# Hybrid decoder layer on eight cores: repeated waits left out, and a new order of the calls in every tile

**Profile.** The page is one execution under the profiler, slowest core; times in us unless marked ns, Lnnn a source line. Parts: engine busy times, 40 slices in busy tenths (PEclk is TensorE's granted clock), DMA queues, the critical chain, the costliest instruction groups (busy, mean ns, idle before and its releaser), DMA issues.

```text
span 954.8 us, 26769 instructions; the slowest of 8 cores (946.4 to 954.8 us)
## 1 busy us (share of the span) xinstructions
PE 878.7 (92%) x7116; PEld 621.8 (65%) x7116; DVE 737.7 (77%) x1396; ACT 791.2 (83%) x1562; POOL 437.7 (46%) x833
## 2 busy tenths in 40 slices
PE   5567889999999999999999999999999999999996
PEld 2345657667686767767676766767676776767662
DVE  3475648878888888888888888888878788886874
ACT  2357678898988889898988889898888989889992
POOL 5122335535345544525455544525545453642562
PEclk9989989999999999999999999999999999999998
DMA  9999952151503224260714314150423316042213
GB/s 180 206 170 209 161 106 73 35 140 34 139 25 117 68 59 114 35 151 13 150 36 111 74 37 137 35 150 12 121 65 88 86 36 149 25 83 68 63 34 122
DMA packets 95264, 88.75 MB, mean 93 GB/s; under 512 B 74129, under 2 KB 74641, under 8 KB 95121
## 3 DMA queue, kind: packets, MB, share of 16 engines
q1 hardware_dynamic: 87152, 71.52, 28.8%
q0 software_dynamic: 7824, 15.47, 10.5%
q10 hardware_dynamic: 146, 0.05, 0.0%
HBM read 67.88 MB, written 16.78 MB: 89 GB/s over the span
## 4 chain that ended last, share of the span: by engine, by line
PE 61%; issue 10%; POOL 8%; ACT 8%; DVE 6%; DMA 5%; POOLq 1%; DVEq 0%; ACTq 0%; SPq 0%
PE pb L262 20%; PE pb L391 11%; PE pb L403 11%; PE pb L247 8%; DMA PT<-P 3%; ACT P L849 2%; POOL UB L1697 2%; POOL sgl L1712 2%; POOL HST L1710 2%; PE pb L380 1%; POOL LM L1704 1%; DVE LU L1219 1%; PE pb L369 1%; POOL sbf L1729 1%; PE pb L442 1%
## 5 line engine op out<-in xcount | busy, mean ns | idle before, releaser
L262 PE MATMUL pb<-ht,W 128*128 128x256 bf16 x3072 | 366.1, 275 | 7.6 <-ACT sgl L783 2.6
L262 PEld LDWEIGHTS pb<-ht,W 128*128 128x128 bf16 x3072 | 296.3, 98 | 54.6 <-issue 18.4
L1219 DVE SCALAR_TENSOR_TENSOR LU<-pb,PV,LU 128x256 f32<-128x256 f32 x384 | 169.1, 477 | 35.2 <-ACT LU L741 21.4
L1697 POOL CAST UB<-LU 128x256 bf16<-128x256 f32 x128 | 64.5, 506 | 245.1 <-DVE LU L1219 244.5
L247 PE MATMUL pb<-ht,W 128*128 128x259 bf16 x1024 | 137.4, 280 | 1.3 <-DVE ht L1156 0.9
L1704 POOL TENSOR_TENSOR LM<-LM,IU 128x256 f32<-128x256 f32 x128 | 87.9, 692 | 95.5 <-ACT LM L775 95.2
L1241 DVE TENSOR_TENSOR_SCAN LM<-LA,HST,LM 128x256 f32<-128x256 f32 x128 | 111.4, 880 | 23.7 <-POOL LM L1704 23.7
L391 PE MATMUL pb<-W,sgl 128*128 128x512 bf16 x512 | 120.6, 379 | 5.3 <-POOL sgl L1712 5.1
L403 PE MATMUL pb<-W,sgx 128*128 128x512 bf16 x512 | 120.8, 379 | 0.1
L247 PEld LDWEIGHTS pb<-ht,W 128*128 128x128 bf16 x1024 | 98.9, 99 | 27.8 <-issue 4.4
L741 ACT ACTIVATE LU<-pb,PV 128x256 f32<-128x256 f32 x128 | 71.4, 558 | 27.7 <-PE pb L247 25.9
(11 more groups left out here) (136 smaller groups left out, 1542.0 us busy)
## 6 DMA issues: line engine op xcount, KB each, us to landing
xl<-x SPq DMA_DIRECT2D x64, 512.0 KB, 5.8
out<-xl SPq DMA_DIRECT2D x31, 512.0 KB, 2.8
W<-w POOLq DMA_DIRECT2D x12, 1024.0 KB, 33.3
WKV<-wkv POOLq DMA_DIRECT2D x2, 1024.0 KB, 56.6
W2G<-w SPq DMA_DIRECT2D x2, 1024.0 KB, 15.1
MX<-mem SPq DMA_DIRECT2D x2, 512.0 KB, 12.7
WAI<-wai POOLq DMA_DIRECT2D x1, 512.0 KB, 16.0
PT<-P SPq DMA_TRANSPOSE x32, 3.2
```

The lines of the kernel that those rows point to most:

```text
L262: m = e.matmul(out=PB[b][:, off + i * T:off + (i + 1) * T], lhsT=W1[:, piece, dc, (c0 + i) * 128:(c0 + i + 1) * 128], rhs=HT[t % 2][:, dc, ...
L1219: m = e.scalar_tensor_tensor(out=LU[:, n % 4, :], in0=PB[b][:, kk:kk + T], scalar=pv(PV_CONVW + 4 * c + kk), in1=LU[:, n % 4, :], op0=ALU. ...
L1697: e.tensor_copy(out=UB[:, n % 4, :], in_=LU[:, n % 4, :]).then_inc(p_ub, 1)
```

**Starting point.**

| | before |
|---|---|
| device time, median of 3 runs | 957.36 us |
| the profiled execution's own time | 956.32 us |
| its span on the slowest core (core 7) | 954.8 us |
| PE busy | 878.7 us (92%) |
| ACT, DVE, POOL busy | 791.2, 737.7, 437.7 us |
| PE busy in 0 to 150 us | 17.21 + 14.37 + 23.52 + 24.52 + 26.96 = 106.6 us |
| PE busy in 150 to 865 us | 697.0 us of 715 |
| PE busy in 920 us to the end | 23.57 us |
| DMA share of the slices, first 120 us | 0.97 to 1.07 |
| `lg` (line 256) idle behind POOL's cast, whole run | 25.8 us |

**Reference program.**

```python
h = rms_norm(x, norm_g[l])
proj = h @ w_in[l]                                   # 1024 -> 4624
u_lru, q_gla, k_gla, v_gla, g_lr, q_xa, gate = jnp.split(proj, split_points, axis=-1)
u = causal_depthwise_conv(u_lru, conv_w[l], conv_b[l])
y_lru = rg_lru(u, ...)                               # 8 heads of 128, linear recurrence over time
y_gla = gla(q_gla, k_gla, v_gla, g_lr, ...)          # 4 heads, chunks of 64
mem_n = rms_norm(mem, mem_norm_g[l])
y_xa = memory_cross_attention(q_xa, mem_n, w_mem_kv[l])   # 256 memory tokens
y = jnp.concatenate([y_lru, y_gla, y_xa], axis=-1) * jax.nn.silu(gate)
x = x + y @ w_out[l]
return rms_norm(x, final_norm_g)
```

**Patch.** Two things. First, a wait for a count that the same queue has already seen is left out: TensorE, VectorE and GpSimd get a helper `first(...)` that is true only for the first call with a key, and the repeated waits on weights, on the normalised input, on gates and on state counts hang on it. Second, the calls of all five engines' lists, the queue of DMA issues included, stand in a new order, in the first tiles, in the loop and in the last tiles. The arithmetic of each call is the same. Two PSUM details go with the order: all six broadcast matmuls `gb` now use the ring of four, and a call whose place moved takes another bank of its ring. GpSimd's weight loads stand between its compute calls rather than ahead of them.

```diff
+            waited = set()
+            def first(*what):
+                if what in waited:
+                    return False
+                waited.add(what)
+                return True
             def w1(p):
-                e.wait_ge(ld_w1[p], 16)
+                if first("w1", p):
+                    e.wait_ge(ld_w1[p], 16)
             def ht_ready(t):
+                if not first("ht", t):
+                    return
...
# TensorE, first calls
-            for gi in range(6):
-                b = begin(("gb", gi), RA if gi < 4 else RT)
...
+            gb(0)
+            gb(1)
+            gb(2)
+            gb(3)
             tr(0, 0)
+            gb(4)
+            gb(5)
             tr(0, 1)
+            u(0, 1)
+            glr(0)
             u(0, 0)
...
# TensorE, the loop, first half (before)
-    lg(t-1,3) outb(t-2,0,1) lg(t-1,4) outa(t-2,1,0) lg(t-1,5) q(t-1) outa(t-2,1,1) pvm(t-2,1)
-    u(t-1,6) outb(t-2,1,0) sc(t-1,0,1) outb(t-2,1,1) u(t-1,7) kv(t-1) g(t-1,7) g(t-1,5)
-    lg(t-1,6) g(t-1,6) att(t-1,0) g(t-1,2) glr(t) g(t-1,3) g(t-1,4) lg(t-1,7) att(t-1,1)
# (after)
+    q(t-1) pvm(t-2,1) sc(t-1,0,1) lg(t-1,5) u(t-1,7) outa(t-2,1,0) outb(t-2,1,0) g(t-1,7)
+    kv(t-1) att(t-1,0) g(t-1,3) outa(t-2,1,1) glr(t) att(t-1,1) outb(t-2,1,1) g(t-1,4)
+    g(t-1,5) g(t-1,2) lg(t-1,6) lg(t-1,7) g(t-1,6) sc(t-1,1,0)
...
# GpSimd, first calls
             w1l(1)
-            rs0(0)
-            rs0(1)
             w1l(7)
             cstl()
+            rs0(0)
+            w1l(6)
+            rs0(1)
+            halo(1)
             w1l(2)
-            w1l(6)
-            w1l(8)
-            wkvl(0)
-            wkvl(1)
-            w1l(4)
-            w1l(3)
-            w1l(5)
+            rsa(1)
             cast(0, 0)
             cast(0, 1)
...
+            w1l(8)
```

More of the change, by code:

```diff
@@ L241, in u @@
                 last_ht[t] = ("u", t, c)
-                if t:
+                if t and first("halo", t):
                     e.wait_ge(p_halo, t)
@@ L304, in glr @@
                 last_ht[t] = ("glr", t)
-                e.wait_ge(ld_wgl, 16)
+                if first("wgl"):
+                    e.wait_ge(ld_wgl, 16)
                 ht_ready(t)
@@ L323, in att @@
                 b = begin(("att", t, j), RB, (d_atm, NSUB * t + j + 1))
-                e.wait_ge(d_qz, t + 1)
-                e.wait_ge(d_kd, t + 1)
+                if first("qk", t):
+                    e.wait_ge(d_qz, t + 1)
+                    e.wait_ge(d_kd, t + 1)
                 for h in range(4):
@@ L333, in kv @@
                 for j in range(NSUB):
-                    e.wait_ge(*released("v", t, j))
+                    if first("v", t, j):
+                        e.wait_ge(*released("v", t, j))
                     for h in range(4):
@@ L364, in sc @@
                 b = begin(("sc", t, j, hp), RB)
-                e.wait_ge(*released("xq", t, hp))
+                if first("xq", t, hp):
+                    e.wait_ge(*released("xq", t, hp))
                 if t == 0:
@@ L385, in outa @@
                 for fc in range(8):
-                    if fc == 0:
+                    if fc == 0 and first("lru", t):
                         e.wait_ge(y_lru, 8 * (t + 1))
-                    if fc % 4 == 0:
+                    if fc % 4 == 0 and first("w2", fc // 4):
                         e.wait_ge(ld_w2[fc // 4], 16)
@@ L395, in outb @@
                 for fc in range(8, 16):
-                    if fc == 8:
+                    if fc == 8 and first("gla", t, j):
                         e.wait_ge(y_gla, NSUB * t + j + 1)
-                        e.wait_ge(d_w2g, 2)
-                    if fc == 12:
+                        if first("w2g"):
+                            e.wait_ge(d_w2g, 2)
+                    if fc == 12 and first("xa", t, j):
                         e.wait_ge(y_xa, NSUB * t + j + 1)
-                        e.wait_ge(ld_w2[2], 16)
+                        if first("w2", 2):
+                            e.wait_ge(ld_w2[2], 16)
                     sg, i = gate_buf(t, fc)
@@ L407, in tr @@
                 b = begin(("tr", t, j), RT, (d_ht if j else a_ht, t + 1))
+                if t == 0 and j == 0:
+                    e.wait_ge(d_idn, 1)
+                    e.wait_ge(p_init, 1)
                 e.wait_ge(d_xn, NSUB * t + j + 1)
@@ L411, in tr, with gb @@
                 m.then_inc(full[b], 1)
+            def gb(gi):
+                b = begin(("gb", gi), RA)
+                if gi == 0:
+                    e.wait_ge(ld_rows, 16)
+                    e.wait_ge(p_onf, 1)
+                e.matmul(out=PB[b][:, :], lhsT=ONF[:, :], rhs=RW[:, gi * 512:(gi + 1) * 512], start=True, stop=True).then_inc(full[b], 1)
             def mtr(mc):
@@ L461, in pe_program @@
+            k(0)
+            lg(0, 4)
+            tr(1, 1)
             u(0, 6)
[L462 to L465, removed]
             lg(0, 5)
-            v(0, 0)
             mtr(0)
             g(0, 1)
+            u(0, 7)
+            g(0, 0)
+            u(1, 0)
+            xq(0, 1)
+            u(1, 1)
+            v(0, 1)
+            q(0)
+            mtr(1)
+            glr(1)
             lg(0, 6)
-            u(0, 7)
-            v(0, 1)
+            v(0, 0)
@@ L490, in pe_program @@
             sc(0, 0, 1)
-            sc(0, 1, 0)
[L492 to L499, removed]
+            v(1, 0)
+            lo(1)
+            att(0, 1)
+            o(0, 0)
+            g(0, 5)
+            ones(0, 0)
+            g(0, 6)
+            g(0, 4)
+            lg(1, 1)
+            sc(0, 1, 0)
+            xq(1, 0)
+            xq(1, 1)
             g(0, 2)
-            u(1, 3)
@@ L518, in pe_program @@
             sc(1, 0, 0)
[L519 removed]
             outb(0, 0, 0)
+            outb(0, 0, 1)
+            lg(1, 4)
             for t in range(T0, NT - 1):
[L522 to L606, removed]
+                q(t - 1)
+                pvm(t - 2, 1)
+                sc(t - 1, 0, 1)
+                lg(t - 1, 5)
+                u(t - 1, 7)
+                outa(t - 2, 1, 0)
+                outb(t - 2, 1, 0)
+                g(t - 1, 7)
+                kv(t - 1)
+                att(t - 1, 0)
+                g(t - 1, 3)
+                outa(t - 2, 1, 1)
+                glr(t)
+                att(t - 1, 1)
@@ new lines, in pe_program @@
+                outb(t - 2, 1, 1)
+                g(t - 1, 4)
+                g(t - 1, 5)
+                g(t - 1, 2)
+                lg(t - 1, 6)
+                lg(t - 1, 7)
+                g(t - 1, 6)
+                sc(t - 1, 1, 0)
+                xq(t, 0)
+                u(t, 0)
+                u(t, 1)
+                o(t - 1, 0)
+                u(t, 2)
+                sc(t - 1, 1, 1)
+                v(t, 0)
+                ones(t - 1, 0)
+                g(t, 0)
+                g(t, 1)
@@ new lines, in pe_program @@
+                lg(t, 0)
+                lo(t)
+                v(t, 1)
+                lg(t, 1)
+                pvm(t - 1, 0)
+                o(t - 1, 1)
+                u(t, 3)
+                lg(t, 2)
+                xq(t, 1)
+                u(t, 4)
+                k(t)
+                u(t, 5)
+                ones(t - 1, 1)
+                outa(t - 1, 0, 0)
+                sc(t, 0, 0)
+                outa(t - 1, 0, 1)
+                outb(t - 1, 0, 0)
+                lg(t, 3)
@@ L607, in pe_program @@
+                outb(t - 1, 0, 1)
+                u(t, 6)
+                lg(t, 4)
             q(14)
             sc(14, 0, 1)
+            lg(14, 5)
+            pvm(13, 1)
             outa(13, 1, 0)
+            u(14, 7)
             kv(14)
-            lg(14, 4)
             outb(13, 1, 0)
+            outa(13, 1, 1)
+            att(14, 0)
+            att(14, 1)
+            outb(13, 1, 1)
+            g(14, 5)
+            g(14, 3)
             g(14, 7)
-            u(14, 7)
-            lg(14, 5)
@@ L747, in th @@
                 e.wait_ge(*filled("lg", t, c))
-                if np_ >= NLA:
+                if np_ >= NLA and n % 2 == 0:
                     e.wait_ge(d_scan, 2 * (np_ - NLA + 1))
@@ L779, in silu @@
                 e.wait_ge(*filled("g", t, p))
-                if t >= 2:
+                if t >= 2 and t not in gates:
+                    gates.add(t)
                     e.wait_ge(*filled("out", t - 2, NSUB - 1, 1))
@@ L903, in act_program @@
+            eqk(0)
+            ea(0, 1)
+            tap0(0, 7)
+            em(0, 1)
+            silu(0, 0)
+            sqa(2, 1)
             tap0(1, 0)
             tap0(1, 1)
+            xc(0, 1)
+            el(0, 1)
+            ex(0, 1)
+            glrc(1)
+            th(0, 6)
+            silu(1, 0)
+            th(0, 7)
             ea(0, 2)
-            el(0, 1)
-            th(0, 7)
             em(0, 2)
             ea(0, 3)
+            tap0(1, 2)
             el(0, 2)
-            enx(1)
@@ L1036, in act_program @@
-            gln(13, 1)
-            gex(13, 1)
-            eqk(14)
```

(272 more changed lines are left out.)

830 lines of the change are left out of this document (290 added, 540 removed).

**Predicted.** The prediction took TensorE to set the time from about 150 us on, with transfers bounding much of the start. It summed 957.4 - 6 (loop) - 4 (start) - 0.4 (tail) = 947 us, range 931 to 962 us.

**Effect.** Change in run time: -3.6%.

The changed kernel takes 922.4 us against 957.4 us, a ratio of 0.964 with a 95% interval of [0.9617, 0.9663]: 35 us less. The spans of the eight cores went from 946.4 to 954.8 us down to 913.4 to 923.7 us, at the same mean granted clock (0.98 to 0.99). In some executions of any of these kernels the cores of one die show a lower clock and the time is longer; all times and ratios here are of the others.

What follows compares the result with a forecast made beforehand.

Steps and rivals of the forecast that it cites:

- What bounds the kernel: From about 150 us on, TensorE sets the time; over 150 to 865 us it idles only 18 us.
- The loop: Over 150 to 865 us, about half of TensorE's 16.1 us idle behind cast and recurrence goes, some 6 us.
- That is all a new order can win there: Over 150 to 865 us, a new order can win only TensorE's 18 us of idle, including 12.5 and 3.6 us waits.
- The start: First 150 us: of 13.3 us TensorE waits for GpSimd behind its weight issues, 4 us go; transfers bound much else.
- The rival: GpSimd's weight loads behind waiting compute calls land late: start grows 10 us, loop gains nothing, 967 us; no separate chance given.
- The waits left out buy almost nothing: TensorE's projection groups start 1.75 us apart, 109 ns per matmul with all waits, without gaps; removing waits alone gains almost nothing.
- The tail: At the end TensorE idles 11.4 of 35 us, bound by a chain of dependent steps; gain 0 to 1 us.

**Why the prediction was wrong.**

The forecast was 947 us, in a range of 931 to 962; measured were 922.4 us. The direction was right, the size was a third of the real one (10 against 35 us). The main cause of the outcome is the new order of calls: with it alone, and every wait put back, the kernel took 0.970 of the time of before, 28.7 us less. About 17 us of that are the loop, about 12 the start. The steps that failed are the two terms of the sum for the loop and for the start.

- **What bounds the kernel.** TensorE from 150 us on: right. In the middle of the changed kernel it is busy 55.00 of 55 us. The total was read a little wrong: from 150 to 865 us TensorE was busy 694.98 us and not 697.0, so it idled 20 us and not 18; nothing in the sum hangs on it.
- **The loop, forecast 6 us, measured 18 to 19.5: the main miss.** The step summed TensorE's recorded idle behind GpSimd's cast and behind the gated recurrence, 16.1 us over 150 to 865 us, and took "about half" of it, which it set at 6. No row stood behind the half. With the new order and every wait put back, the idle that TensorE's records mark over 12 middle tiles fell from 18.1 to 0.2 us (mean of the eight cores), and those tiles took 17.9 us less, 52.74 us each instead of 54.23. With the waits left out too they took 52.61 us each, 19.5 us less in all.
- **"That is all a new order can win there": close, but partly by luck.** Recorded idle is not the whole loss. A matmul of 256 columns takes 273 ns in the record, and the next one starts 109 ns after it; where the next one is late, the first 0.16 us are still covered by the old one's drain and count as busy. The gate matmul with 1.05 us of recorded idle was 1.21 us late from start to start. By the Trainium skill ("TensorE: Matmul & The Clock Gate", "Single matmul latency" and, for the isolated gap, "Back-to-back issue gap") a warm matmul of N columns has a latency of about (398 + N)/2.4 ns and a gap of N/2.4 + 2.5 ns, 272.5 and 109.2 ns at N = 256; this trace agrees with both. The same section puts a sustained stream of N = 512 at about 131 ns per matmul; here eight of them start 216 ns apart, and the measurement decides: the isolated formula fits this kernel. Over those 12 tiles the marked stops of the kernel before cost 22.8 us from start to start, not 18.1. With the order alone, though, gaps too short to be marked grew from 17.3 to 22.5 us, and the net gain came back to 17.9.
- **The start, forecast 4 us, measured 12: the size and the reason were wrong.** The step took from TensorE's 43.4 idle us only the 13.3 us of waits for GpSimd's casts, held them to come from the weight issues ahead of the casts, and took 4. In the kernel before, GpSimd had issued its first 11 large loads by 17.6 us; ahead of three of the four casts that TensorE waited for it then idled 12.7, 8.2 and 3.5 us for VectorE. With the new lists but the loads back in their old place, the waits for casts were 1.8 us. The rest was held to be bound by the transfers. They do fill the DMA engines (share near 1 until 120 us), but 7 to 8 us hung on the sequence of the loads. With the new order in the loop and the old start, the call that opens tile 2's low-rank product came at 181.1 us; with the new start at 169.8.
- **The rival, weight loads behind compute calls make a weight late, 967 us.** It had the right place and the wrong sign. With the loads put back ahead of the first casts in the old sequence, the changed kernel took 929.7 instead of 922.4 us: TensorE waited 11.4 us for the gate weights that its new list uses early and that the old sequence asks for last. In the changed kernel itself it waited 2.0 us for weights in the first 150 us.
- **The waits left out buy almost nothing: right for long calls, wrong for short ones.** The sum has nothing for them. With them alone left out the kernel was 2.2 us faster (0.9977), and in the new order they give some 3 to 6 us. The step looked behind one call of 16 matmuls, where four waits are hidden. Behind a call of two, the projection started 0.33 us later with its waits and 0.11 us without, and the gap bore no idle mark.
- **The tail, forecast 0 to 1 us:** right as far as the runs can tell. From the low-rank product of tile 14 to the end the changed kernel is 8.8 us shorter, but that call stands later in the new loop, by about as much.

The theory that one late producer makes the loop slow fell too. With the cast moved ahead of the call it stood behind, TensorE's 12.5 us of waits for it vanished and the kernel gained 4.6 us. With VectorE's neighbour of that cast moved instead, they vanished as well and the kernel gained nothing: 8.0 and 7.7 us of waits for PSUM banks came instead. So in the old loop several hand-overs were near their limit at once, and the order as a whole took nearly all the marked idle away. That is shown for the whole, not for any call of it.

**What to carry to other kernels.**

Read a gain from tile to tile, not from recorded idle alone: each stop hides 0.16 us of a matmul's drain, short gaps hide altogether, and here they grew when the long ones went. If a whole order is replaced, do not halve the idle without a row that says which half stays. Where several waits of one ring end close together, removing the longest gives back only the distance to the next, so price a new order of everything differently from a repair of one call. While weights still arrive, the loads belong in the order in which the first tile uses them, and have to be checked whenever that order changes.

**What the runs showed of the hardware.**

VectorE and GpSimd hold each other up one instruction at a time. GpSimd's multiply `gx` and its cast in the kernel before, and VectorE's queue beside them (start us, duration us, operation, count):

```profile
504.35 2.23 POOL L1736 TENSOR_TENSOR sgx<-sgx,GRS 128x512 bf16<-128x512 bf16 x1 [3.83 <-ACT GRS L832]
506.52 1.39 POOL L1697 CAST UB<-LU 128x256 bf16<-128x256 f32 x1
```

```profile
504.27 1.27 DVE L1187 SCALAR_TENSOR_TENSOR hb<-xl,RSA,NGB 128x1024 bf16<-128x1024 f32 x1
505.47 2.19 DVE L1202 SCALAR_TENSOR_TENSOR xl<-xl,RSO,FGB 128x1024 f32<-128x1024 f32 x1
```

`gx` begins at 504.35, just behind VectorE's L1187, which ends at 505.54; `gx` ends at 506.58, 1.04 us later, where it takes 1.16 us undisturbed. L1202 begins in the meantime and ends 1.08 us behind `gx`, where it takes 1.28 us undisturbed, and the cast that begins during L1202 ends 0.25 us behind it, against 0.40 us by itself. These times fit an instruction that waits for the other engine's to end, and not one that shares with it. With L1202 moved away from the cast, the cast took 0.39 us, and `gx`, still beside L1187, 2.23. The Trainium skill ("SBUF — State Buffer", "Who interferes with whom") says that a VectorE instruction with two SBUF inputs contends with a GpSimd instruction that reads SBUF, and calls the contention of the shared ports an exclusive lock. This trace agrees: both VectorE instructions read two wide SBUF tensors.

In the middle of the changed kernel the same instructions are shorter: the mean of GpSimd's 26 `gx` is 1,652 ns before and 1,163 ns after. The wide VectorE multiply and the scan, before from 150 to 855 us:

```profile
L1241 DVE TENSOR_TENSOR_SCAN LM<-LA,HST,LM 128x256 f32<-128x256 f32 x103 | 90.3, 886 | 22.0 <-POOL LM L1704 22.0
L1202 DVE SCALAR_TENSOR_TENSOR xl<-xl,RSO,FGB 128x1024 f32<-128x1024 f32 x25 | 42.7, 1710 | 0.0
```

and after (busy us, mean ns, idle before; the same two operations, whose lines are L1226 and L1187 there):

```profile
L1226 DVE TENSOR_TENSOR_SCAN LM<-LA,HST,LM 128x256 f32<-128x256 f32 x106 | 82.3, 787 | 1.9 <-POOL LM L1686 1.1 <-POOL HST L1692 0.8
...
L1187 DVE SCALAR_TENSOR_TENSOR xl<-xl,RSO,FGB 128x1024 f32<-128x1024 f32 x27 | 35.6, 1320 | 13.2 <-POOL RSO L1648 13.2
```

That is 886 to 787 ns for the scan and 1,710 to 1,320 ns for the multiply; over the whole run VectorE is busy 27.0 us and GpSimd 20.0 us less. The order does it, as the multiply takes 1,320 ns in the new order with all waits back too. How much of the 35 us this gave was not isolated, and the run that took one such meeting away gained nothing by itself.
